# Storing the output: one transfer for the four residues of a tile instead of four

### What does this kernel compute?

```python
def reference(x, norm_gains, ...):
    for layer in range(DEPTH):                       # DEPTH = 2
        g = norm_gains[layer]
        h = rms_norm(x, g[0])
        ...                                          # attention of this layer
        x = x + rms_norm(h, g[1])
        h = swiglu(rms_norm(x, g[2]), w_gate_up[layer], w_down[layer])
        x = x + rms_norm(h, g[3])
    return x                                         # (1, 256, 1024) float32
```

### Which lines change?

The helper `store` drops the residue from its arguments. A transfer now covers all 128 partitions of a tile; its side in DRAM is a pattern of 4 residues by 32 tokens by the columns, with the residue outermost. Tile 0 is one transfer of 512 KB issued by SyncE, the first half of tile 1 is one of 256 KB issued by SyncE, and the second half one of 256 KB issued by ScalarE. SyncE waits for three transfers.

```diff
-        def store(queue, t, r, half=None):
+        def store(queue, t, half=None):
 
             cols = slice(0, D) if half is None else slice(HALF * half, HALF * half + HALF)
             queue.wait_ge(x_made, 6 * NT + 2 * t + (2 if half is None else half + 1))
-            queue.dma_start(by_residue(out[0])[r, t][:, cols], xn[HR * r:HR * r + HR, t, cols]).then_inc(out_stored, 16)
+            queue.dma_start(by_residue(out[0])[:, t][:, :, cols], xn[:, t, cols]
+                            ).then_inc(out_stored, 16)
...
             swiglu(1, FB0)
-            for r in range(R):
-                store(sp, 0, r)
-            for half in range(2):
-                for r in (0, 3):
-                    store(sp, NT - 1, r, half)
-            sp.wait_ge(out_stored, 16 * 3 * R)
+            store(sp, 0)
+            store(sp, NT - 1, 0)
+            sp.wait_ge(out_stored, 16 * 3)
...
-            for half in range(2):
-                for r in (1, 2):
-                    store(act, NT - 1, r, half)
+            store(act, NT - 1, 1)
```

### Where does the old version spend its time?

The page is one execution under the profiler, slowest core; times in us unless marked ns, Lnnn a source line. Parts: engine busy times, 40 slices in busy tenths (PEclk is TensorE's granted clock), DMA queues, the critical chain, the costliest instruction groups (busy, mean ns, idle before and its releaser), DMA issues.

```text
span 757.3 us, 13417 instructions
## 1 busy us (share of the span) xinstructions
PE 747.5 (99%) x4651; PEld 643.9 (85%) x4651; DVE 522.4 (69%) x738; ACT 420.9 (56%) x633; POOL 168.1 (22%) x298
## 2 busy tenths in 40 slices
PE   8999999999999999999999999999999999999996
PEld 7999988888888888999899898898888878888884
DVE  5788997876766657778666667568637675666653
ACT  3866667454343344866776766767746444433421
POOL 1000001225100000236656646674002000000000
PEclk9999999999999999999999999999999999999999
DMA  7745575599876575669687795696743987767602
GB/s 232 208 128 167 173 242 196 177 288 244 242 230 200 186 220 139 163 158 246 159 232 154 157 239 148 163 222 185 238 140 93 257 274 220 209 189 236 226 14 56
DMA packets 181571, 144.87 MB, mean 191 GB/s; under 512 B 29336, under 2 KB 170240, under 8 KB 181536
## 3 DMA queue, kind: packets, MB, share of 16 engines
q1 hardware_dynamic: 153344, 131.45, 55.9%
q0 software_dynamic: 6784, 7.41, 5.7%
q10 hardware_dynamic: 21408, 5.54, 5.0%
HBM read 138.02 MB, written 1.11 MB: 184 GB/s over the span
## 4 chain that ended last, share of the span: by engine, by line
PE 93%; DMA 2%; DVE 2%; issue 1%; ACT 1%; POOL 0%; DVEq 0%; POOLq 0%; SPq 0%; ACTq 0%
PE ps L1256 19%; PE ps L1257 19%; PE ps L1258 19%; PE ps L1504 10%; PE ps L1506 5%; PE ps L1262 3%; PE ps L1264 3%; PE ps L1263 3%; DMA work<-work 2%; PE ps L1567 1%; PE ps L1333 1%; PE ps L1350 1%; PE ps L1335 1%; PE ps L1336 1%; PE ps L1308 1%; PE ps L1532 1%
## 5 line engine op out<-in xcount | busy, mean ns | idle before, releaser
L841 DVE TENSOR_TENSOR w_lo<-raw,w_hi 128x2048 fp32r<-128x2048 f32 (+2 forms) x144 | 280.0, 1960 | 62.1 <-ACT w_hi L536 62.1
L536 ACT ACTIVATE w_hi<-raw 128x2048 fp32r<-128x2048 f32 (+2 forms) x144 | 233.2, 1638 | 81.5 <-DVE work L1085 29.8
L1256 PE MATMUL ps<-w_hi,xt 128*128 128x512 f32 x352 | 137.7, 391 | 0.0
L1258 PE MATMUL ps<-w_hi,xt 128*128 128x512 f32 x352 | 137.0, 389 | 0.0
L1257 PE MATMUL ps<-w_lo,xt 128*128 128x512 f32 x352 | 137.0, 389 | 0.0
L705 ACT ACTIVATE work<-ps,stat 128x256 f32<-128x256 f32 x44 | 21.0, 477 | 158.2 <-PE ps L1258 156.1
L445 POOL TENSOR_SCALAR stat<-stat 128x1 f32<-128x1 f32 x15 | 9.7, 648 | 407.4 <-ACT work L552 383.4
L1256 PE MATMUL ps<-w_hi,ot 128*128 128x512 f32 x240 | 94.9, 395 | 0.4 <-DVE ot L1106 0.4
L1257 PE MATMUL ps<-w_lo,ot 128*128 128x512 f32 x240 | 93.5, 390 | 0.0
L1258 PE MATMUL ps<-w_hi,ot 128*128 128x512 f32 x240 | 93.5, 390 | 0.0
L475 POOL DMA_DIRECT2D work<-bias_rows x128 | 71.4, 558 | 39.6 <-DVE ot L1106 25.8
(11 more groups left out here) (153 smaller groups left out, 1272.8 us busy)
## 6 DMA issues: line engine op xcount, KB each, us to landing
raw<-in_w_gate_up SPq DMA_DIRECT2D x88, 512.0 KB, 4.8
raw<-in_w_kv_b SPq DMA_DIRECT2D x96, 256.0 KB, 4.1
raw<-in_w_down SPq DMA_DIRECT2D x22, 1024.0 KB, 4.9
raw<-in_w_q_b SPq DMA_DIRECT2D x48, 256.0 KB, 4.6
raw<-in_w_qkv_a SPq DMA_DIRECT2D x23, 512.0 KB, 5.3
raw<-in_w_o_a SPq DMA_DIRECT2D x4, 1024.0 KB, 6.2
work<-bias_rows POOLq DMA_DIRECT2D x128, 32.0 KB, 3.6
raw<-in_w_o_b SPq DMA_DIRECT2D x4, 1024.0 KB, 7.0
```

The source lines that it names most:

```text
L536: act.activation(w_hi[:, s % CUT, 0:size(s)], raw[:, s % RAW, 0:size(s)], ACT.Copy).then_inc(hi_made, 1)
L841: dve.tensor_tensor(w_lo[:, c, 0:n], raw[:, s % RAW, 0:n], w_hi[:, c, 0:n].bitcast(F32), ALU.subtract).then_inc(lo_made, 1)
L1256: mm(out, xs[0], ws[0], start=start, stop=False)
L1258: return mm(out, xs[1], ws[0], start=False, stop=stop)
```

### How fast was the old version?

| what | value |
|---|---|
| median of three runs | 757.46 us |
| the profiled execution's own time | 759.1 us |
| its span in the trace | 757.3 us |
| TensorE busy | 747.5 us, 99% of the span |
| VectorE, ScalarE, GpSimd busy | 522.4, 420.9, 168.1 us |
| bytes moved by DMA | 144.87 MB, mean 191 GB/s |
| written to HBM | 1.11 MB |

### What was predicted before the run?

TensorE bounds the kernel up to about 750 us, then the output stores: bytes from 750.5 us, 13.1 us of data on four engines and a 1.9 us tail, 8.2 us later. Leaning slightly lower, it predicted 765.2 us, range 762.0 to 768.8 us.

### Faster or slower?

Change in run time: +1.2%.

The changed kernel takes 767.8 us (median of five runs, 766.68 to 768.47); before it is 757.76 us in the same series (757.18 to 760.7). The ratio is 1.0124, with a 95% interval of 1.0111 to 1.0137: 1.2% slower, about 9.4 us; the medians lie 10.0 us apart. The span of the profiled execution is 765.9 us, 8.6 us longer than before.

A forecast was written before the change was run, and what follows sets the result against it.

The forecast's parts named there:

- The main cause: Output stores: outermost DRAM dimension becomes the residue, size 4, so each transfer runs on four DMA engines, the same for all three.
- The gain: Issuing the output stores: nine issues of about 0.43 us removed, bringing the last issue forward by some 0.7 us.
- The data: Output stores: 262 KB on each of four engines take 11.0 to 16.0 us, 13.1 us at 20 GB/s.
- The tail: Behind the last stored bytes: the span ends 1.9 us after them, as before the change.
- The sum: End of the span: 763.4 to 768.4 us, 6.1 to 11.1 us later; 8.2 us later at the chosen rate.
- a first packet: Start of the output stores: bytes start at 750.5 us and queue without a gap.
- the likeliest value: Time of the changed kernel: 765.2 us; slower by over 0.3% given 0.91.

### Why was the prediction right, and where a term was off?

**The main cause.** The merged transfers run on 4 instead of 16 DMA engines, because their side in DRAM has the residue, of size 4, as its outermost dimension. The trace shows 4 small packets for each transfer instead of 16 and a DMA share of about 0.25 for 12 us. With the same three transfers written as 16 by 8 rows (the same bytes, to other places of the output) the kernel took 758.3 us, ratio 0.9988 (0.9976 to 1.0) to before; with 8 by 16 rows 1.0018 (1.0006 to 1.0029); as made, with 4 by 32, 1.0124 (1.0111 to 1.0137); and with two residues in each of six transfers 1.0223 (1.0192 to 1.0255, two runs). The prediction named this step ahead of the run. The Trainium skill, "DMA: Bandwidth & Descriptors", section "Why a DMA increments its semaphore by 16 and not by 1", states the rule: the largest number up to 16 that divides the slowest dimension of both sides. The counts of 16, 8, 4 and 2 packets for each transfer agree with it, and a share of 0.25 under three transfers agrees with its statement that a transfer takes the lowest-numbered engines, as then all three take the same four.

The launches differ by up to 1.4 us in when the part ahead of the stores ends. Counted from the start of GpSimd's last operation in each trace, which removes that, the ends line up:

| stores | engines for each | last GpSimd operation starts, us | span, us | from one to the other, us |
|---|---|---|---|---|
| before, twelve transfers | 16 | 751.06 | 757.3 | 6.2 |
| before, tile 1 not stored | 16 | 750.13 | 756.4 | 6.3 |
| three, 16 by 8 rows | 16 | 750.84 | 757.1 | 6.3 |
| three, 8 by 16 rows | 8 | 749.96 | 758.3 | 8.3 |
| after, tile 1 not stored | 4 | 749.69 | 758.9 | 9.2 |
| after, three, 4 by 32 rows | 4 | 751.08 | 765.9 | 14.8 |
| six, 2 by 32 rows | 2 | 749.84 | 774.6 | 24.8 |

**The gain.** The prediction let nine saved issues bring the last one forward by some 0.7 us. The last issue started 0.7 us earlier but ended only 0.4 us earlier, as an issue for 128 partitions took 0.55 to 0.70 us where one for 32 took 0.32 to 0.43 us; the first packet came 1.3 us after the start of the issue instead of 0.9 us. Nothing of this could reach the end even with 16 engines, as the row with 16 by 8 rows shows: it ends 6.3 us behind GpSimd's last operation, as the kernel before does.

**The data.** The prediction had 262 KB on each engine, at 20 GB/s between bounds of 16.4 and 24 GB/s, 13.1 us. Measured: 751.09 to 765.2 us, 14.1 us, 18.6 GB/s, inside the bounds. The packets of all four engines took 52 us in sum, 13.0 us for each, so a busy engine moved 20.2 GB/s, which is the rate that the prediction took. What it missed is that the four do not finish together: two were through at 763.0 us and two at 765.2 us, which makes the last end 1.1 us later than an even finish would. The reason given for the choice, that a long stream keeps an engine fuller, held only for tile 1, so the rate came out by luck: the 2 KB packets of tile 1 took 21.5 us in sum instead of 29.9 us before. The 4 KB packets of tile 0 took 30.4 us in sum on four engines and 31.0 us on 16 before, 0.24 us each in both, where the fastest took 0.159 us. So the slow start (37 GB/s at 754 us, 100 GB/s at 758 us) costs no more engine time than the first store did before, but on four engines it is spread over 9 us. With the first transfer alone it was still there, 8.5 us for what takes 5.1 us at the fastest packets, so the later transfers don't cause it. What does is open.

**The tail, the step that failed.** The prediction took the 1.9 us from the last byte to the end of before as a fixed tail behind the stores. Before, SyncE was released at 756.1 us, 0.7 us after the last packet, and then waited 1.0 us for GpSimd's drain, which ended at 757.1 us. With the eight stores of tile 1 left out the kernel before took the same time, ratio 0.9998 (0.9985 to 1.0011), and SyncE waited 3.9 us at its end. After the change the stores outlast the drain by far, and from the last packet at 765.2 us to the end it takes 0.7 us. So 1.2 us of the added time were absorbed: 0.8 us of the wait for the drain (1.0 us before, 0.2 us after), and 0.4 us between the last packet and SyncE's release (0.7 us before, 0.3 us after), which is not explained.

**The sum.** The last packet ended at 765.2 instead of 755.4 us, 9.8 us later, and the tail was 1.2 us shorter: 8.6 us, which is the growth of the span. The prediction had 8.2 us, because a data term 1 us too short and a first packet 0.6 us too early were partly offset by a tail 1.2 us too long; that they nearly cancel is luck. The time of 767.8 us lies inside the range of 762.0 to 768.8 us and 2.6 us above the likeliest value. Only 0.4 us of that is the sum's error. The traced execution of before took 759.1 us, 1.3 us above its median, and that of after 767.59 us, 0.2 us below its own, so the medians lie about 1.5 us farther apart than the two traces. Another 0.3 us is the median of before, 757.76 us with five runs and 757.46 us with the three that the prediction had, and the rest that it leaned lower than its own sum. Runs of the kernel before spread over 3.5 us (757.18 to 760.7 us).

### What carries over to other kernels?

Before transfers are merged, write down the outermost dimension of both sides: it decides how many DMA engines work, and one of 4 where 16 are to be had makes a fourfold share for each. The Trainium skill, "DMA: Bandwidth & Descriptors", section "Rules for kernel authors", advises an outermost dimension that is a multiple of 16; the runs here with 16, 8, 4 and 2 agree. In a profile the small packets divided by the number of transfers give that number of engines at once, and the DMA share shows whether it is the same few that are busy. And before time is looked for in the last stores, see what else ends last: leave the last of them out, and if the time stays, as it did here, no better way to store can gain anything as long as the rest stays as it is.

### What did the runs show of the hardware that was not expected?

- GpSimd's drain at the end of the program lasted 6.07 us in every one of the seven traces, counted from just before its last operation, which itself takes 0.55 us. It sets a floor of about 6.3 us between that operation and the end; in the traces with 16 engines for each store it was the last to finish. Whether the kernel ends earlier without that operation was not run.
- A transfer of 512 KB on four engines, alone, moved 29 to 74 GB/s in its first 5 us and 94 GB/s behind them, at about the same busy share. Its fastest 4 KB packets took 0.159 us and its slowest 0.73 us. Two of its engines needed 6.7 us at most for 131 KB and the other two up to 8.5 us. The cause is open.
- A large transfer in three dimensions costs more to issue: 0.55 to 0.76 us for one of 128 partitions against 0.43 us at most for one of 32, and its first packet comes about 0.4 us later. With two engines for each of six transfers two later issues even lasted 1.5 and 3.2 us.
